# The first stage of a two-block kernel rebuilt: token weights as whole 4096-byte rows in eight slots, one bias product, a new order of VectorE, GpSimd and loads

## The chip, the cores and the metric

The kernel runs on all 8 cores of one Trainium2 chip (trn2). A core has TensorE (PE; its weight loads are listed as PEld), VectorE (DVE), ScalarE (ACT), GpSimd (POOL) and SyncE (SP), which here issues the loads. Cores 0 to 3 are one die, 4 to 7 the other. The metric is device time in microseconds (us) of the slowest core, median of the runs; lower is better.

## The reference, cut to what matters

Two transformer-like blocks run over 256 tokens of width 1024. The change lies in the first stage of the first block:

```python
c_act = jax.nn.silu(c)
mod = jnp.dot(c_act, ada_w[l]) + ada_b[l]
sh1, sc1, g1, sh2, sc2, g2 = jnp.split(mod, N_MOD, axis=-1)
h = modulate(rms_norm(x, norm1_g[l]), sh1, sc1)          # h * (1 + scale) + shift
z = jnp.einsum('bsd,de->bse', h, w_in[l]) + b_in[l]
mq, mk, mv, mo, mi, mf, aq, ak, av, ga, gb = jnp.split(z, split_points, axis=-1)
```

After it come the two mixers (an mLSTM and an attention with rotary positions), an output product, a gated feed-forward layer, and a second block with a state-space mixer and a layer of retrieved experts. None of that is touched. Everything is float32.

## The kernel before

Each core computes the last 32 tokens that it owns and carries along the tokens ahead of them, so all cores load the same weights. A float32 product is made of three products of float32r halves: a weight is split into `w_hi` (a cast on ACT) and `w_lo` (`raw - w_hi`, a subtraction of 128x512), the activations likewise into `h_hi` and `h_lo`.

Weights stream in **units** of 512 KB (128 partitions x 1024 float32), issued by SP in program order, each split in two **halves** of 512 columns. The first 16 units (`tok`) are the weights of the attention's q, k, v and the mLSTM's v: four blocks of 512 output columns, for eight chunks `kc` of the 1024 input features. Then come `gates` (1 unit) and `feat` (28 units), and so on. Raw units have four slots (`raw`), and four more in the arena (`raw_first`) for units 4 to 7 only. The split halves have four slots: ACT may cast half n when half n-4 has been used by PE.

In the first stage the halves run as `kc` outer, block inner: 32 halves, each used by 6 matmuls of 128x512 (two token tiles, three products). PE waits for `h_lo` of chunk kc, and then for the `w_lo` of each half. One tok unit holds a chunk of two blocks, so it is loaded as 256 rows of 2048 bytes (`load(..., 512)`).

The modulation needs `c_act @ ada_w`: 16 units of `ada` (8 for the shift, 8 for the scale) are multiplied and summed on DVE by one operation each (`ada_block`, 128x1024 with an accumulator). Chunk j of `h` needs ada blocks j and 8+j, `inverted(j)` (x times the inverse root mean square), four small ACT steps (`first_h(j)`), and `first_h_lo(j)` on DVE.

What sets the order of the work:

- **SP** issues ada j, ada 8+j and two tok units for each j, after c, positions, bias, columns of constants, x and the mask; one queue, so the loads land in this order. From unit 8 a tok load waits until both halves of the unit in its slot have been lowered.
- **POOL** writes the constants, then makes `w_lo` of all halves up to unit 60 (`lower_weights`, L737).
- **DVE** runs `ada_block`, `first_h_lo`, `inverted` in turns (L1281 to L1298), with the rotary angles (`angles`, L1242) behind turn 1 and the attention masks (`masks`, L1263) behind turn 2. Behind the last turn it runs three more ada blocks, and then turns q and k by their angles (the rope, L1308 to L1312), which empties the four banks of PSUM `psD`; then the gates' rows (L1314 to L1330) and the convolution of the mLSTM's q and k (L1353 on).
- **ACT** casts the halves (L804) and runs `first_h` between them.
- **PE** puts the bias into eight banks ahead of the stage, by two products each (upper and lower half of the bias, 4 rows).

```python
            for kc in range(KC):
                load_ada(ada[kc])
                load_ada(ada[KC + kc])
                for pair in range(0, TOK_BLOCKS, 2):
                    load(tok_chunks[:, pair:pair + 2, kc // 2, kc % 2 * 512:kc % 2 * 512 + 512], 512)
```

Of the kernel before, what the change touches and what calls it, by code (L numbers as in the profile page):

```python
# [29 lines left out]
P = 128  # L30
T = 256
# [54 lines left out]
UNITS = sum(n for _, n in STREAM)  # L86
SLOTS = 4
# [130 lines left out]
def two_mixers_program(nc, x, c, c_2, pos, valid_in, cols_in, bias_tok, pool_w, keys, ada, ada2, gates, tok, feat, proj,  # L218
                       wout, gateup, down, dt, xbc, own_units, expert_down, expert_up, out):
    with ExitStack() as ctx:  # L220
# [58 lines left out]
        def temp(*shape):  # L279
# [3 lines left out]
            for s in shape:  # L283
# [11 lines left out]
        bias_hi, bias_lo = [at_place(n, ARENA + BIAS_AT + at, 512, F32R)[:, :]  # L295
                            for n, at in (("bias_hi", 512), ("bias_lo", 1024))]
# [28 lines left out]
        def raw_half(n):  # L325
            at = n % 8 * HALF
            return (raw_first if 8 <= n < 16 else raw)[:, at:at + HALF]
# [210 lines left out]
        own_full = [(full, 1) for full in loaded_once]  # L538
# [47 lines left out]
        def _(sp):  # L586
            sp.dma_start(c_one, c[:, :]).then_inc(sem("c_in"), 16)
            sp.dma_start(pos_i[:, :], pos[:, :]).then_inc(sem("pos_in"), 16)
            sp.dma_start(bias_rows[0:TOK_BLOCKS, 0:512], bias_tok[:, :]).then_inc(sem("bias_in"), 16)
            sp.dma_start(cols[:, :], cols_in[:, :]).then_inc(sem("cols_in"), 16)  # L590
            for z in range(2):
                sp.dma_start(xT[:, 4 * z:4 * z + 4, :], x[:, 4 * z:4 * z + 4, :]).then_inc(sem(f"x_in{z}"), 16)
            sp.dma_start(valid[:, :], valid_in[:, :]).then_inc(sem("valid_in"), 16)
            units, adas = Count(), Count()

            def load(src, width=1024):

                n = units.n
                units.n += 1
                if n >= 2 * SLOTS:  # L600


                    v = 2 * (n - (SLOTS if n >= 3 * SLOTS else 2 * SLOTS)) + 2
                    sp.wait_ge(lo_ready, v)
                own_place = SLOTS <= n < 2 * SLOTS
                dst = (raw_first if own_place else raw)[:, n % SLOTS * 1024:(n % SLOTS + 1) * 1024]
                if width < 1024:
                    dst = dst.rearrange("p (a n) -> p a n", n=width)
                sp.dma_start(dst, src).then_inc((raw_first_full if own_place else raw_full)[n % SLOTS], 16)
# [11 lines left out]
            tok_chunks = tok.rearrange("(b q) p n -> p b q n", b=TOK_BLOCKS)  # L621
            for kc in range(KC):
                load_ada(ada[kc])
                load_ada(ada[KC + kc])
                for pair in range(0, TOK_BLOCKS, 2):
                    load(tok_chunks[:, pair:pair + 2, kc // 2, kc % 2 * 512:kc % 2 * 512 + 512], 512)
# [86 lines left out]
        def _(pool):  # L713
# [12 lines left out]

            halves = Count()
# [13 lines left out]
            for first, n in ((0, DVE_FIRST), (DVE_LAST, UNITS - DVE_LAST)):  # L741
                halves.n = 2 * first
                if first:

                    pool.wait_ge(lo_ready, halves.n)
                lower_weights(n)
# [25 lines left out]
        def _(act):  # L772
# [9 lines left out]
            act.wait_ge(sem("bias_in"), 16)  # L782
            rows = slice(0, TOK_BLOCKS)
            nc.scalar.copy(bias_hi[rows, :], bias_rows[rows, 0:512]).then_inc(sem("bias_hi"), 1)
# [7 lines left out]
            def split_half():  # L792
# [6 lines left out]
                if 8 <= n < 16 and n % 2 == 0:  # L799
                    act.wait_ge(raw_first_full[n // 2 % SLOTS], 16)  # L800
                elif n % 2 == 0:
                    at = 16 * (n // 8 + (1 if n < 8 else 0))
                    act.wait_ge(raw_full[n // 2 % SLOTS], at)
# [54 lines left out]
            act.wait_ge(sem("c_banks"), 2)  # L858
            for k in range(2):
                own(nc.scalar.copy(c_row[:, 0, k * 512:(k + 1) * 512], c_banks[:, k * 512:(k + 1) * 512]))  # L860
            act.sem_inc(sem("c_kept"), 1)
# [25 lines left out]
            for j in range(KC):  # L887
# [3 lines left out]
                if j == 3:  # L891
                    act.wait_ge(sem("angles"), 1)
# [237 lines left out]
        def _(dve):  # L1130
# [111 lines left out]
            def angles():  # L1242
# [6 lines left out]
                for k, quarter in ((0, 0.25), (1, 0.0)):  # L1249
# [6 lines left out]
                    if quarter:  # L1256
                        own(V.tensor_scalar(r, r, 1.5707963267948966, None, ALU.add))
# [1214 lines left out]
```

## Time and profile before

| | us |
|---|---|
| median of 3 runs (683.08 to 687.82) | 684.46 |
| the profiled execution, whole | 688.94 |
| its slowest core (core 5), first to last instruction | 687.1 |
| its fastest core (core 1) | 675.4 |
| first stage on core 5: first tok product to first `gates` product | 26.39 to 90.15 |

The trace is of core 5 unless a group says otherwise. Times count from the first instruction of the core. An engine is busy when it works on an instruction; loads are listed by their issue on SP, with the time until they land. A wait is put down to the instruction that ended it.

### The profile page before, as it was taken

Reading aid. Unit: us, or ns where it says so; the run is one execution under the profiler, and the core shown is the slowest. Engines: PE = TensorE matmul, PEld = TensorE weight load, DVE = VectorE, ACT = ScalarE, POOL = GpSimd, SP = SyncE. Lnnn points to the kernel's source line nnn. Section 1 sums busy time; section 2 is a strip of 40 time slices with the busy share of each in tenths; the row PEclk is TensorE's granted clock in tenths of the full one; section 3 lists DMA queues with packets and bytes.
Section 4 is the critical chain, followed back from the end, with each engine's and each line's share of the span. In section 5 each row is a group of like instructions: output and inputs, shape, how many; then the busy total and the mean of one; then the engine's idle time right before and its main releaser. Section 6 shows DMA issues by size and latency. Waiting matters only on the chain. (4 is left out here: it accounts for less than half of the span.)

```text
span 687.1 us, 10600 instructions; the slowest of 8 cores (675.4 to 687.1 us)
## 1 busy us (share of the span) xinstructions
PE 577.2 (84%) x3982; PEld 492.5 (72%) x3982; DVE 492.9 (72%) x995; ACT 302.8 (44%) x589; POOL 278.4 (41%) x219
## 2 busy tenths in 40 slices
PE   5679899999998989999999999999999870085086
PEld 2457699989997889999999999999976440021022
DVE  3788588999694868888898887775986468904612
ACT  4446475686747544655555554444654120000000
POOL 1569788577587862000000000012940017777400
PEclk9988788888888989999999999998999885589578
DMA  7995977498665788499999999969989819999980
GB/s 195 295 271 162 281 224 248 134 297 274 211 220 180 246 302 249 144 339 334 328 315 324 307 318 334 328 200 326 305 280 352 310 40 319 336 328 338 318 283 17
DMA packets 52365, 182.29 MB, mean 265 GB/s; under 512 B 5717, under 2 KB 6101, under 8 KB 52186
## 3 DMA queue, kind: packets, MB, share of 16 engines
q1 hardware_dynamic: 43098, 148.05, 66.9%
q0 software_dynamic: 9216, 33.56, 14.8%
q8 instruction: 32, 0.52, 0.3%
q14 instruction: 19, 0.16, 0.1%
HBM read 181.46 MB, written 0.13 MB: 264 GB/s over the span
## 5 line engine op out<-in xcount | busy, mean ns | idle before, releaser
L737 POOL TENSOR_TENSOR w_lo<-raw,w_hi 128x512 fp32r<-128x512 f32 x136 | 199.3, 1485 | 285.7 <-ACT w_hi L804 283.8
L804 ACT CAST w_hi<-raw 128x512 fp32r<-128x512 f32 x268 | 163.9, 621 | 171.3 <-PE psD L1855 118.1
L1150 DVE SCALAR_TENSOR_TENSOR arena<-arena 128x1024 f32<-128x1024 f32 x87 | 126.4, 1460 | 9.5 <-DMA arena<-ada 8.6
L1163 DVE TENSOR_TENSOR w_lo<-raw,w_hi 128x512 fp32r<-128x512 f32 x132 | 89.4, 689 | 31.8 <-ACT w_hi L804 31.2
L1855 PE MATMUL psD<-h_hi,w_hi 128*128 128x256 f32 x368 | 107.3, 291 | 5.3 <-DVE h_lo L1220 3.3
L1858 PE MATMUL psD<-h_lo,w_hi 128*128 128x256 f32 x368 | 106.4, 289 | 0.0
L1859 PE MATMUL psD<-h_hi,w_lo 128*128 128x256 f32 x368 | 106.4, 289 | 0.0
L1855 PE MATMUL psA<-h_hi,w_hi 128*128 128x256 f32 x336 | 101.0, 301 | 2.9 <-POOL w_lo L737 2.8
L2350 PE MATMUL psA<-arena 128*32 128x512 f32 x128 | 47.6, 687 | 61.5 <-DVE arena L1808 59.6
L1859 PE MATMUL psA<-h_hi,w_lo 128*128 128x256 f32 x336 | 99.0, 295 | 0.0
L1858 PE MATMUL psA<-h_lo,w_hi 128*128 128x256 f32 x336 | 99.0, 295 | 0.0
L2350 PEld LDWEIGHTS psA<-arena 128*32 128x32 f32 x128 | 12.0, 120 | 96.6 <-issue 54.8
L1855 PEld LDWEIGHTS psD<-h_hi,w_hi 128*128 128x128 f32 x368 | 73.4, 199 | 6.6 <-DVE h_lo L1220 4.0
L1855 PEld LDWEIGHTS psA<-h_hi,w_hi 128*128 128x128 f32 x336 | 69.4, 207 | 6.2 <-POOL w_lo L737 3.0
L1858 PEld LDWEIGHTS psD<-h_lo,w_hi 128*128 128x128 f32 x368 | 73.5, 200 | 0.0
L1859 PEld LDWEIGHTS psD<-h_hi,w_lo 128*128 128x128 f32 x368 | 73.4, 199 | 0.0
L1858 PEld LDWEIGHTS psA<-h_lo,w_hi 128*128 128x128 f32 x336 | 69.6, 207 | 0.0
L1859 PEld LDWEIGHTS psA<-h_hi,w_lo 128*128 128x128 f32 x336 | 69.6, 207 | 0.0
L1803 DVE SCALAR_TENSOR_TENSOR arena<-arena,own_map 128x1024 f32<-128x1024 f32 x32 | 38.9, 1247 | 32.4 <-DMA arena<-expert_down,expert_ids 32.2
L764 POOL DMA_INDIRECT arena<-expert_down,expert_ids x32 | 30.3, 946 | 64.5 <-DVE expert_ids L1759 56.2
L1855 PE MATMUL psD<-f_hi,w_hi 128*128 128x256 f32 x176 | 49.9, 283 | 0.3 <-issue 0.3
L1858 PE MATMUL psD<-f_lo,w_hi 128*128 128x256 f32 x176 | 50.0, 284 | 0.0
(406 smaller groups left out, 1099.6 us busy)
## 6 DMA issues: line engine op xcount, KB each, us to landing
arena<-ada SPq DMA_DIRECT2D x96, 512.0 KB, 7.0
raw<-gateup SPq DMA_DIRECT2D x44, 512.0 KB, 7.0
arena<-own_units SPq DMA_DIRECT2D x30, 512.0 KB, 9.2
raw<-feat SPq DMA_DIRECT2D x28, 512.0 KB, 4.9
raw<-down SPq DMA_DIRECT2D x22, 512.0 KB, 6.7
raw<-tok SPq DMA_DIRECT2D x12, 512.0 KB, 15.8
base_slots<-own_units SPq DMA_DIRECT2D x12, 512.0 KB, 8.6
raw<-xbc SPq DMA_DIRECT2D x10, 512.0 KB, 6.1
```

Of the source, the lines that this page charges most:

```text
L737: nc.gpsimd.tensor_tensor(w_lo[:, s * HALF:(s + 1) * HALF], raw_half(n), w_hi[:, s * HALF:(s + 1) * HALF].bitcast(F32), ALU.subtract).then ...
L764: nc.gpsimd.indirect_dma_start(peer_rows[:, n % PEER_SLOTS, :], None, (expert_down, expert_up)[kind], bass.IndirectOffsetOnAxis(ap=expert_ ...
L804: nc.scalar.copy(w_hi[:, n % SLOTS * HALF:(n % SLOTS + 1) * HALF], raw_half(n)).then_inc(hi_ready, 1)
L1150: V.scalar_tensor_tensor(out=block, in0=block, scalar=1.0, in1=c_row[:, which, :] if c is None else c, op0=ALU.mult, op1=ALU.mult, accum_o ...
L1163: V.tensor_tensor(w_lo[:, w], raw[:, n % 8 * HALF:(n % 8 + 1) * HALF], w_hi[:, w].bitcast(F32), ALU.subtract).then_inc(lo_ready, 1)
L1803: V.scalar_tensor_tensor(out=row, in0=row, scalar=1.0, in1=h_tok, op0=ALU.mult, op1=ALU.mult, accum_out=dots[:, tile, k:k + 1]).then_inc(s ...
L1855: first = mm(o, w[0], m[0], start=start, stop=False, skip_group_check=True)
L1858: mm(o, w[0], m[1], start=False, stop=False, skip_group_check=True)
L1859: return mm(o, w[1], m[0], start=False, stop=stop, skip_group_check=True)
L2350: last = mm(b[q:q + OWN, :], coef_sel[:, tile, k, :], row[:, z * HALF:(z + 1) * HALF], start=tile == 0 and k < TILE_HEADS, stop=tile == PA ...
```

## The change

- **Loads.** A tok unit is now loaded as it lies: 128 rows of 4096 bytes, holding one block for two chunks. Four units (a group) serve two chunks; groups alternate between `raw` and `raw_first`, so tok units have eight slots. A unit of group 2 or 3 waits for the second half of the unit in its slot. The order of issue is new: x right behind c, then bias (twice), constants, and whole groups of ada and tok; positions and mask come behind the first tok group.
- **DVE** now makes `w_lo` of the 32 tok halves (`lower_half`), copies `c_act` out of PSUM (before: ACT), and hands angles and masks to **POOL**, which makes `w_lo` from `gates` on. In DVE's order one half stands behind each ada block. The three ada blocks that stood ahead of the rope stand behind it.
- **Bias.** Upper half on partitions 0 to 3, lower half on 32 to 35, zeros between: one product of 36 rows for a bank in place of two of 4. The upper half is cast by ACT behind its squares, the lower made by POOL.

```diff
         def raw_half(n):
+
+            if n < 2 * TOK_UNITS:
+                at = n % TOK_BLOCKS * 1024 + n // TOK_BLOCKS % 2 * HALF
+                return (raw_first if n // (2 * TOK_BLOCKS) % 2 else raw)[:, at:at + HALF]
...
+            sp.wait_ge(sem("eps_set"), 2)
+            for first in (0, LO_ROWS):
+                sp.dma_start(bias_rows[first:first + TOK_BLOCKS, 0:512], bias_tok[:, :]).then_inc(sem("bias_in"), 16)
...
+            def load_tok(src):
...
+                group, s = divmod(n, TOK_BLOCKS)
+                if group >= 2:
+
+                    sp.wait_ge(lo_ready, (2 * (group - 2) + 1) * TOK_BLOCKS + s + 1)
+                dst, full = (raw_first, raw_first_full) if group % 2 else (raw, raw_full)
+                sp.dma_start(dst[:, s * 1024:(s + 1) * 1024], src).then_inc(full[s], 16)
...
+            load_ada_pair(0)
+            load_tok_group(0)
+            sp.dma_start(pos_i[:, :], pos[:, :]).then_inc(sem("pos_in"), 16)
+            sp.dma_start(valid[:, :], valid_in[:, :]).then_inc(sem("valid_in"), 16)
+            load_ada_pair(1)
+            load_ada_pair(2)
+            load_tok_group(1)
+            load_ada_pair(3)
+            load_ada_pair(4)
+            load_tok_group(2)
+            for kc in (5, 6, 7):
+                load_ada_pair(kc)
+            load_tok_group(3)
             for n in range(3):
                 load_ada(ada[2 * KC + n])
             load(gates[0])
...
+            angles()
+            masks()
...
-            for first, n in ((0, DVE_FIRST), (DVE_LAST, UNITS - DVE_LAST)):
+            for first, last in ((TOK_UNITS, DVE_FIRST), (DVE_LAST, UNITS)):
...
+            ada_block(0, 0)
+            ada_block(0, KC)
+            dve.wait_ge(d_drained, D_AT["ssq1"] + 1)
+            own(V.reciprocal(rinv[:, :], rms[:, :]))
+            inverted(0)
+            lower_half()
+            first_h_lo(0)
+            ada_block(0, 1)
+            ada_block(0, KC + 1)
+            inverted(1)
             for j in range(KC):
-                ada_block(0, j)
...
+                lower_half()
+                if j + 2 < KC:
+                    ada_block(0, j + 2)
+                lower_half()
+                if j + 2 < KC:
+                    ada_block(0, KC + j + 2)
+                lower_half()
+                if j + 2 < KC:
+                    inverted(j + 2)
+                if j + 1 < KC:
+                    first_h_lo(j + 1)
+                    lower_half()
             norm_modulated.n = KC
...
+            for j in range(3):
+                ada_block(0, 2 * KC + j)
...
-                for part_ in (bias_hi, bias_lo):
-                    mm(b, block_r[rows, block:block + 1].broadcast_to([TOK_BLOCKS, P]), part_[rows, :],
-                       start=part_ is bias_hi, stop=False, skip_group_check=True)
+                rows = slice(0, LO_ROWS + TOK_BLOCKS)
+                mm(b, block_r[rows, block:block + 1].broadcast_to([LO_ROWS + TOK_BLOCKS, P]), bias_r[rows, :],
+                   start=True, stop=False, skip_group_check=True)
                 return b
```

SP's loads of the first stage, before (x2 and so on: that many in a row; `128x2x512` are the rows of 2048 bytes):

```order
L618 DMA arena<-ada 128x1024 x2
L609 DMA raw<-tok 128x2x512 x2
L618 DMA arena<-ada 128x1024 x2
L609 DMA raw<-tok 128x2x512 x2
L618 DMA arena<-ada 128x1024 x2
L609 DMA arena<-tok 128x2x512 x2
```

And in the change:

```order
L631 DMA arena<-ada 128x1024 x2
L610 DMA raw<-tok 128x1024 x4
L646 DMA pos_i<-pos 128x2
L647 DMA valid<-valid_in 128x256
L631 DMA arena<-ada 128x1024 x4
L610 DMA arena<-tok 128x1024 x4
L631 DMA arena<-ada 128x1024 x4
L610 DMA raw<-tok 128x1024 x4
L631 DMA arena<-ada 128x1024 x6
L610 DMA arena<-tok 128x1024 x4
```

Pairs of ada and tok became groups of four, and the last six ada units stand ahead of the last four tok units.

DVE in the middle of the stage, before: a turn (two ada blocks L1150, h_lo L1220, inverted L1240) with the masks behind it:

```order
L1150 SCALAR_TENSOR_TENSOR arena,mods<-arena 128x1024
L1220 TENSOR_TENSOR h_lo<-arena,h_hi 128x256
L1150 SCALAR_TENSOR_TENSOR arena,mods<-arena 128x1024
L1240 TENSOR_TENSOR arena<-xT,rinv 128x256
L1267 SCALAR_TENSOR_TENSOR mask_first<-valid,mask_ts 128x128
L1269 TENSOR_SCALAR mask_first<-mask_first 128x128
L1270 SCALAR_TENSOR_TENSOR mask_ts<-valid,mask_ts 128x256
L1272 TENSOR_SCALAR mask_ts<-mask_ts 128x256
```

In the change the same engine in the same place: the lowering of weight halves (L1235) around the ada blocks (L1222), inverted (L1318) and h_lo (L1292):

```order
L1235 TENSOR_TENSOR w_lo<-raw,w_hi 128x512 x2
L1222 SCALAR_TENSOR_TENSOR arena,mods<-arena 128x1024
L1235 TENSOR_TENSOR w_lo<-raw,w_hi 128x512
L1222 SCALAR_TENSOR_TENSOR arena,mods<-arena 128x1024
L1235 TENSOR_TENSOR w_lo<-raw,w_hi 128x512
L1318 TENSOR_TENSOR arena<-xT,rinv 128x256
L1292 TENSOR_TENSOR h_lo<-arena,h_hi 128x256
```

Four halves came into each turn, and angles and masks left it.

DVE at the end of the stage, before: the last h_lo, three ada blocks, the rope's first operations:

```order
L1150 SCALAR_TENSOR_TENSOR arena,mods<-arena 128x1024
L1220 TENSOR_TENSOR h_lo<-arena,h_hi 128x256
L1150 SCALAR_TENSOR_TENSOR arena,mods<-arena 128x1024 x3
L1308 TENSOR_TENSOR arena<-psD,arena 128x512
L1309 TENSOR_TENSOR psD<-psD,arena 128x512
```

In the change: the rope's last bank, the three ada blocks, the rows of the gates:

```order
L1358 TENSOR_TENSOR arena<-psD,arena 128x512
L1359 TENSOR_TENSOR psD<-psD,arena 128x512
L1361 TENSOR_TENSOR arena<-arena,psD 128x8x32
L1362 TENSOR_TENSOR arena<-arena,psD 128x8x32
L1222 SCALAR_TENSOR_TENSOR arena,mods<-arena 128x1024 x3
L1366 MEMSET late 16x256
L1370 TENSOR_SCALAR late<-psA,cols 4x256
```

The three blocks moved from ahead of the rope to between the rope and the gates.

## Rows read from the trace of the kernel before

**Rows 1.** Spans: core, time from first to last instruction, mean granted TensorE clock.

```profile
core 3: 683.6 us, clock 0.909
core 5: 687.1 us, clock 0.877
```

**Rows 2.** Timeline of PE: start, us, instruction, count, idle time before and its releaser.

```profile
26.39 0.79 PE L1855 MATMUL psD<-w_hi,h_hi 128*128 128x512 f32 x1 [5.90 <-DVE h_lo L1220]
...
31.43 0.40 PE L1855 MATMUL psA<-w_hi,h_hi 128*128 128x512 f32 x1
31.67 0.39 PE L1858 MATMUL psA<-w_lo,h_hi 128*128 128x512 f32 x1
...
88.84 0.43 PE L1858 MATMUL psA<-w_lo,h_hi 128*128 128x512 f32 x1
89.10 0.43 PE L1859 MATMUL psA<-w_hi,h_lo 128*128 128x512 f32 x1
...
90.15 0.30 PE L1855 MATMUL psA<-h_hi,w_hi 128*128 128x256 f32 x1
```

**Rows 3.** Waits, 0 to 100 us, and SP's own: who waited for whom, total us, times, longest.

```profile
PE psD L1855 <- DVE h_lo L1220: 13.9, 4, 5.9
DVE arena L1150 <- DMA arena<-ada: 8.6, 2, 4.6
...
SPq L609 <- POOL w_lo L737: 47.1, 14, 13.7
```

**Rows 4.** Busy time by stretch: PE, PEld, DVE, ACT, POOL, granted clock, DMA share, GB/s.

```profile
40.00:45.00 5.00, 1.19 (x6) 0.69 (x5) 4.86 (x8) 0.46 (x1) 2.47 (x2) 0.83 0.98 251
45.00:50.00 5.00, 5.00 (x12) 3.88 (x13) 2.34 (x5) 2.42 (x6) 3.37 (x2) 0.50 0.98 253
60.00:65.00 5.00, 4.38 (x16) 2.95 (x16) 4.66 (x5) 2.75 (x7) 5.00 (x4) 0.81 0.43 115
310.00:340.00 30.00, 30.00 (x252) 30.00 (x251) 26.12 (x49) 15.83 (x31) 0.00 (x0) 1.00 0.98 330
```

**Rows 5.** Costliest groups of the whole span: x count, busy us, mean ns, idle before.

```profile
L737 POOL TENSOR_TENSOR w_lo<-raw,w_hi 128x512 fp32r<-128x512 f32 x136 | 199.3, 1485 | 285.7 <-ACT w_hi L804 283.8
...
L1163 DVE TENSOR_TENSOR w_lo<-raw,w_hi 128x512 fp32r<-128x512 f32 x132 | 89.4, 689 | 31.8 <-ACT w_hi L804 31.2
```

**Rows 6.** The first two loads of ada and of tok: issue, and time to landing.

```profile
L618 SPq DMA_DIRECT2D arena<-ada x2: 550/611/672, 3.7 to 4.5; - x2
DMA to landing us min/median/max: 8.6/8.9/9.2
...
L609 SPq DMA_DIRECT2D raw<-tok x2: 797/1356/1915, 5.0 to 7.0; - x2
DMA to landing us min/median/max: 12.4/13.6/14.9
```

**Rows 7.** Timeline of DVE: an ada block, the reciprocal, h_lo, an ada block, rope, gates, convolution.

```profile
13.72 1.22 DVE L1150 SCALAR_TENSOR_TENSOR arena<-arena 128x1024 f32<-128x1024 f32 x1
...
16.01 1.75 DVE L1287 RECIPROCAL rinv<-rms 128x256 f32<-128x256 f32 x1
...
58.41 0.43 DVE L1220 TENSOR_TENSOR h_lo<-arena,h_hi 128x256 fp32r<-128x256 f32 x1 [2.84 <-ACT h_hi L883]
...
82.42 2.30 DVE L1150 SCALAR_TENSOR_TENSOR arena<-arena 128x1024 f32<-128x1024 f32 x1
...
86.88 0.68 DVE L1308 TENSOR_TENSOR arena<-psD,arena 128x512 f32<-128x512 f32 x1
...
95.38 0.42 DVE L1312 TENSOR_TENSOR arena<-arena,psD 128x256 f32<-128x256 f32 x1
...
99.94 0.19 DVE L1353 TENSOR_TENSOR psD<-psD,valid 128x21 f32<-128x21 f32 x1
```

**Rows 8.** Core 3, timeline of PE: the first `gates` product.

```profile
88.95 0.28 PE L1855 MATMUL psA<-h_hi,w_hi 128*128 128x256 f32 x1
```

**Rows 9.** Core 0, waits between 84 and 210 us.

```profile
PE psD L2069 <- DVE arena L1364: 4.5, 1, 4.5
```

## The prediction before the run

> **What bounds the kernel now.** I read the spans first: the slowest core of this execution is core 5 with 687.1 us, core 3 is next with 683.6 [rows 1]. Its 688.94 us as a whole are 1.8 more than the span and 4.5 over the median of 684.46, so I work out a difference on core 5 and take it from the median. Then I read PE's timeline, since the change ends where PE leaves the first stage: the tok products run from 26.39 to the first gates product at 90.15 [rows 2], 63.8 us. Thirty-two halves of six matmuls need far less. Starts lie 0.24 us apart while PE runs at its upper level (2.4 GHz, granted clock 1.00) and 0.26 late in the stage [rows 2], where the granted clock stands at 0.81 [rows 4]: 1.4 or 1.57 us for a half, 46 or 50 us in all. The rest is waiting and a halved clock. The waits tell for what: PE for `h_lo` 13.9 us, behind that DVE for ada loads 8.6, and SP 47.1 for POOL's `w_lo` before it may load on [rows 3]. In the busy time by stretch the DMA engines are 0.98 busy at 251 GB/s between 40 and 50 us, where 310 to 340 us shows 330 at the same share; between 60 and 65 they idle at 0.43 while POOL is busy for all 5.00 us [rows 4]. So the stage is bound in turns by slow loads, by DVE's turn and by POOL. From 90.15 to the end, 597 us, nothing is touched but three DVE operations at the border.
>
> **What the change costs and gives.** *Load.* A unit is 524,288 bytes. At 330 GB/s it takes 1.6 us, at 251 GB/s 2.1 [rows 4]. The nearest rows in the stage itself: the first two ada units land at 3.7 + 8.6 = 12.3 and 4.5 + 9.2 = 13.7, 1.4 us apart; the first two tok units, rows of 2048 bytes, at 17.4 and 21.9, 4.5 apart [rows 6]. All rows will be of 4096 bytes, so I take 1.6 and keep 1.4 and 2.1 for the rivals. That the row length does it is what these rows suggest; a rule speaks against it.
>
> The Trainium skill, "DMA: Bandwidth & Descriptors", section "Why small descriptors are slow (HBM only)", charges some 3 cycles for a packet beside one for each 32 bytes. By that page a row of 2048 bytes takes 67 cycles and two of them 134 against 131 for one of 4096, an estimate of 2% saved. The rate would then stay near the 251 GB/s of the stretch, and the sum would be that of the third case below; the landings 4.5 and 1.4 us apart stand against it.
>
> *When things land.* The second ada unit loses only the mask (128 KB, 0.4 us) ahead of it: 13.3. From there at 1.6 each in the new order, with 0.4 for the mask: tok 0 to 3 14.9 to 19.7; ada 1, 9, 2, 10 21.7 to 26.5; tok 4 to 7 28.1 to 32.9; ada 3, 11, 4, 12 34.5 to 39.3; tok 8 to 11 to 45.7; ada 5, 13, 6, 14, 7, 15 47.3 to 55.3; tok 12 to 15 56.9 to 61.7. The slots' waits on lowered halves all end earlier than this, so the 47.1 us of SP go.
>
> *DVE's turn.* It gains four subtractions of 128x512, 0.69 us each where DVE does them now against 1.49 on POOL [rows 5], and keeps two ada blocks (1.22 alone, 2.30 at 82.42 with POOL at work), one `h_lo` (0.43) and one `inverted` of the same shape [rows 7]. Neighbours overlap a little, so I count 0.65, 1.2 and 0.35: 4 x 0.65 + 2 x 1.2 + 2 x 0.35 = 5.7 us. By the full rows it is 6.1, 2 us more over six turns. POOL no longer runs 128x512 operations beside it, so I take the row of 1.22.
>
> *The stage, followed on DVE.* It works in order, so a late ada block holds the halves behind it. The blocks of ada 0 and 8 end at 14.5, the reciprocal (1.75 [rows 7]) at 16.3, `inverted(0)` and half 0 at 17.3, `h_lo(0)` behind ACT's two steps at 18.0, where PE starts: 8.4 us earlier than now. Ada 1 and 9 end at 22.9 and 24.5, `inverted(1)` at 24.9. Turn 0 finds its loads there and ends at 30.6. Turn 1 lowers a half (31.2), waits for ada 3 (34.5) and ends at 39.6. Turn 2: 45.3. Turn 3 waits from 45.9 to 47.3 for ada 5 and ends at 52.4. Turn 4: 58.1, turn 5: 63.8, which hands PE the first half of chunk 6. Behind it DVE has only halves and one `h_lo` left, and PE sets the pace: 8 x 1.57 = 12.6, so the gates' product stands at **76.4** (75.0 at clock 1.00). That is 13.7 us ahead of core 5's 90.15, and 12.5 ahead of core 3's 88.95 [rows 8].
>
> *The three ada blocks behind the rope.* Now the rope starts at 86.88, its last operation ends at 95.8, and the convolution starts at 99.94, 9.8 behind the gates' product [rows 2, 7]. In the change the last half is lowered about 1.5 us after chunk 7 starts (76.4 - 6.3 + 1.5 = 71.6), the rope takes its 8.9 us to 80.5, the three blocks 3.6 to 6.9 us (1.2 or 2.3 each, as POOL lowers again by then), the gates' rows the 4.1 between 95.8 and 99.94: the convolution starts at 88.2 to 91.5, 11.8 to 15.1 behind the gates' product, 2.0 to 5.3 later than now. Queued behind it are PE's attention scores, which need the banks that it empties: on core 0 PE waits 4.5 us there [rows 9]. Bounds: 0, if the slack further on takes it up, and 5.3. I take 2.5, the middle.
>
> *Costed at nothing.* The 25 small operations of angles and masks move to POOL, where nothing else runs until half 32; even at the 1.49 us of its 128x512 subtraction [rows 5] they would end near 20 + 37 = 57, a few us behind the sine in ACT's turn 3 (about 52), and they are an eighth of that size or less in most cases. Without that cover ACT would stand still with the casts behind the sine. DVE's two copies of `c_act` and the sums of x lie ahead of the landing of ada. The bias (8 products fewer, one cast on ACT, one subtraction of 4 rows on POOL) lies in time in which PE waits for its first `h_lo`, 5.90 us now [rows 2]. Two bias loads in place of one are 8 KB more.
>
> *Sum.* -13.7 + 2.5 = -11.2 us on core 5, span 675.9; core 3 gets -12.5 + 2.5 = -10.0, 673.6, so core 5 stays the slowest. 684.46 - 11.2 = **673 us**.
>
> **The rivals.** *Faster still:* loads land 1.4 us apart as the first ada units do [rows 6]. Then turns 1 and 3 hardly wait, the gates' product stands near 73, and the later slack takes up the moved blocks: -17, 667 us. Against it: all cores load at full rate at once, and 310 to 340 us, where they do, shows 330 GB/s.
>
> *The rows don't load faster:* 2.1 us a unit, as 251 GB/s in the stage [rows 4]. Ada 13 and 14 land at 60 and 64, tok 15 at 76.4; its half is lowered at 77.7, and five halves follow: 85.5. That is -4.6 + 2.5 on core 5 and -3.4 + 2.5 on core 3: 682 to 683, no change that can be told. For it: the share is 0.98 there too, so the engines were not idle but slow; against it the landings above.
>
> *Slower:* the waits between halves bring PE's clock down. Between 40 and 45 us PE was busy for 1.19 of 5, and in the next 5 us the clock stands at 0.50 (1.2 GHz, the lower level), 12 matmuls in 5.00 us [rows 4], 2.5 us a half. The new order has gaps of the same kind: 6 us behind half 0 and 3 in turn 1. While DVE paces (turns 0 to 3) a slow PE costs little. If the clock stays at 0.50 from turn 4 on, the stage ends at 52.4 + 16 x 2.5 = 92.4, and with the moved blocks the kernel takes 684.5 + 2.2 + 2.5 = 689; it decides against the change from some 11 of the last 16 halves on. Against it: DVE's turn of 5.7 leaves PE at 5.4 to 6.3 of work almost no gap from turn 4 on, and in the stretch of 60 to 65 us, with PE busy 4.38 of 5, it stands at 0.81 and not at 0.50 [rows 4].
>
> **How the numbers follow.** A measurement tells about 1%, 6.8 us, from no change: 677.6 and 691.3 are the borders. My forecast has 0.55, with its own range of 669 to 680 (clock 1.00 at the end -1.4, the moved blocks 0 to 5.3, DVE's full rows +2). Faster still 0.17, rows no faster 0.20, slower 0.08. Below 664 and above 684 there is about 0.2, most of it above. Faster by over 1%: four fifths of the first case and all of the second, 0.61. Slower by over 1%: the last case's end, 0.06. Within 1%: the rest, 0.33.
>
> **What the profile would show.** Right: tok loads landing 1.6 us apart; SP's wait on `w_lo` nearly gone; PE's first tok product near 18; DVE's subtraction at 0.69 in the stage; new waits of PE for DVE's `w_lo`, the longest behind half 0 and in turn 1, where DVE waits for ada; the gates' product near 76; the convolution 12 to 15 behind it; everything later moved as a whole. Wrong: loads 2 us apart or more; DVE's ada blocks at 2.3 in the middle of the stage; the clock at 0.50 in chunks 4 to 7; a PE that waits longer behind the convolution than the 5.3 allowed; or a stretch behind the stage that ends at its old time.

## The result and the profile after

The median fell from 683.8 us to **677.0 us** (four runs of each, 676.3 to 677.1 after; 684.46 was the median of the first three runs before): a ratio of 0.989, with a 95% interval of 0.986 to 0.993. The prediction was 673, with a range of 669 to 680 for its own case and about 0.8 of the chances between 664 and 684. In part of the executions of most kernels here the cores of one die show a lower granted clock and end 10 us or more later; the times and ratios leave these out, and where few or none were left (E5, E8, E9; E3's profiled execution is a slow one too), means over cores, or the cores that kept their clock, stand beside.

Spans of the changed kernel's profiled execution (676.3 us as a whole), which answer to [rows 1]:

```profile
core 3: 670.2 us, clock 0.910
core 5: 674.5 us, clock 0.915
```

PE's timeline on core 5, which answers to [rows 2]: start, us, instruction, idle time before and its releaser.

```profile
19.08 0.79 PE L1908 MATMUL psD<-w_hi,h_hi 128*128 128x512 f32 x1 [1.57 <-DVE h_lo L1292]
...
24.97 0.80 PE L1908 MATMUL psD<-w_hi,h_hi 128*128 128x512 f32 x1 [2.96 <-DVE w_lo L1235]
...
37.44 0.79 PE L1908 MATMUL psA<-w_hi,h_hi 128*128 128x512 f32 x1 [3.04 <-DVE w_lo L1235]
...
77.52 0.28 PE L1908 MATMUL psA<-h_hi,w_hi 128*128 128x256 f32 x1
...
93.79 0.36 PE L1908 MATMUL psD<-h_hi,w_hi 128*128 128x256 f32 x1 [3.63 <-POOL w_lo L812]
```

The stage runs from 19.08 to 77.52, where it ran from 26.39 to 90.15. It has two gaps of 3 us, both of them waits for a `w_lo` of DVE. The last row is new: 16 us behind the stage PE stands still for 3.63 us, for a `w_lo` that POOL makes of the `feat` weights. The waits from 0 to 100 us and SP's own, which answer to [rows 3]:

```profile
DVE arena L1222 <- DMA arena<-ada: 7.0, 4, 3.9
...
DVE h_lo L1292 <- ACT h_hi L955: 6.6, 4, 2.2
...
ACT late L972 <- DVE late L1377: 5.5, 1, 5.5
...
PE psD L1908 <- POOL w_lo L812: 4.1, 2, 3.6
...
PE psD L1908 <- DVE w_lo L1235: 3.8, 2, 3.0
...
SPq L610 <- DVE w_lo L1235: 25.0, 8, 9.5
```

Of PE's 13.9 us for `h_lo` the 1.57 ahead of the stage are left, and SP waits 25.0 us for DVE's `w_lo` where it waited 47.1 for POOL's. Busy time by stretch, with the columns of [rows 4]:

```profile
12.00:60.00 48.00, 39.06 (x125) 29.43 (x126) 36.54 (x65) 23.90 (x49) 15.82 (x25) 0.91 1.00 329
...
40.00:45.00 5.00, 5.00 (x16) 3.87 (x16) 5.00 (x10) 1.29 (x3) 0.00 (x0) 0.64 1.01 349
45.00:50.00 5.00, 5.00 (x24) 4.14 (x23) 3.22 (x8) 3.82 (x8) 0.00 (x0) 1.00 0.97 290
60.00:65.00 5.00, 5.00 (x23) 4.14 (x23) 5.00 (x10) 3.41 (x8) 0.00 (x0) 1.00 1.01 355
```

The loads now run at a share of 1.00 from 12 to 60 us. The kernel before has this in the first stretch:

```profile
12.00:60.00 48.00, 34.78 (x114) 26.23 (x115) 36.73 (x60) 23.63 (x47) 28.49 (x18) 0.91 0.90 266
```

So where did the time go? From the timelines of all eight cores, as means: the first `gates` product came at 87.4 us before and at 75.7 after, **11.7 us sooner** (core 5: 90.2 to 77.5). From there to the first `proj` product (the product that takes up the two mixers' results) it took 122.3 us before and 126.3 after: **4.0 us were given back** in a stretch in which only three DVE operations moved. That makes -7.7, where the median fell by 6.8. The rest of the kernel, which no edit here touches, took 470.6 us before and 468.1 after on the mean; I credit those 2.5 us to neither kernel, as this part varies by more from run to run (465.9 to 471.5 in the runs below).

### The profile page after: what moved, and what is told of

Read it like the earlier page. It is cut to its first block and busy times, and to the rows that moved or that the text cites. A ratio compares the mean times of both kernels' runs of the same rounds, so it can differ in the third digit from the quotient of the medians.

```text
span 674.5 us, 10597 instructions; the slowest of 8 cores (667.4 to 674.5 us)
## 1 busy us (share of the span) xinstructions
PE 557.9 (83%) x3974; PEld 478.2 (71%) x3974; DVE 496.7 (74%) x1008; ACT 300.1 (45%) x587; POOL 247.3 (37%) x214
## 3 DMA queue, kind: packets, MB, share of 16 engines
q0 software_dynamic: 9216, 33.56, 15.1%
## 5 line engine op out<-in xcount | busy, mean ns | idle before, releaser
L812 POOL TENSOR_TENSOR w_lo<-raw,w_hi 128x512 fp32r<-128x512 f32 x112 | 162.4, 1473 | 296.2 <-ACT w_hi L877 293.5
L877 ACT CAST w_hi<-raw 128x512 fp32r<-128x512 f32 x260 | 158.2, 618 | 156.9 <-PE psD L1908 100.9
L1222 DVE SCALAR_TENSOR_TENSOR arena<-arena 128x1024 f32<-128x1024 f32 x87 | 121.4, 1403 | 7.8 <-DMA arena<-ada 7.0
L1235 DVE TENSOR_TENSOR w_lo<-raw,w_hi 128x512 fp32r<-128x512 f32 x148 | 100.7, 693 | 31.7 <-ACT w_hi L877 30.9
L1908 PE MATMUL psA<-h_hi,w_hi 128*128 128x256 f32 x336 | 98.5, 293 | 5.3 <-POOL w_lo L812 5.1
L1911 PE MATMUL psA<-h_lo,w_hi 128*128 128x256 f32 x336 | 96.3, 287 | 0.0
L1912 PE MATMUL psA<-h_hi,w_lo 128*128 128x256 f32 x336 | 96.3, 287 | 0.0
L1908 PEld LDWEIGHTS psD<-h_hi,w_hi 128*128 128x128 f32 x368 | 72.4, 197 | 11.2 <-issue 4.4
L2401 PEld LDWEIGHTS psA<-arena 128*32 128x32 f32 x128 | 11.7, 119 | 95.6 <-issue 51.5
L1908 PEld LDWEIGHTS psA<-h_hi,w_hi 128*128 128x128 f32 x336 | 65.7, 196 | 9.0 <-POOL w_lo L812 5.6
L1911 PEld LDWEIGHTS psA<-h_lo,w_hi 128*128 128x128 f32 x336 | 65.8, 196 | 0.0
L1912 PEld LDWEIGHTS psA<-h_hi,w_lo 128*128 128x128 f32 x336 | 65.7, 196 | 0.0
L1908 PE MATMUL psD<-f_hi,w_hi 128*128 128x256 f32 x176 | 49.9, 283 | 0.3 <-issue 0.3
```

Source lines behind the costliest of these rows:

```text
L812: nc.gpsimd.tensor_tensor(w_lo[:, s * HALF:(s + 1) * HALF], raw_half(n), w_hi[:, s * HALF:(s + 1) * HALF].bitcast(F32), ALU.subtract).then ...
L877: nc.scalar.copy(w_hi[:, n % SLOTS * HALF:(n % SLOTS + 1) * HALF], raw_half(n)).then_inc(hi_ready, 1)
L1222: V.scalar_tensor_tensor(out=block, in0=block, scalar=1.0, in1=c_row[:, which, :] if c is None else c, op0=ALU.mult, op1=ALU.mult, accum_o ...
L1235: V.tensor_tensor(w_lo[:, w], raw_half(n), w_hi[:, w].bitcast(F32), ALU.subtract).then_inc(lo_ready, 1)
L1908: first = mm(o, w[0], m[0], start=start, stop=False, skip_group_check=True)
L1911: mm(o, w[0], m[1], start=False, stop=False, skip_group_check=True)
```

## The experiments

All are edits of the changed kernel. The means are over the eight cores of the profiled execution: the first `gates` product, and the time from it to the first `proj` product.

| run | edit | gates | to proj | time, us |
|---|---|---|---|---|
| before | | 87.4 | 122.3 | 683.8 |
| after | | 75.7 | 126.3 | 677.0, ratio 0.989 [0.986, 0.993] |
| E1 | three ada blocks into turns 6 and 7 | 74.8 | 120.6 | 669.1 to 671.3, ratio 0.979 [0.972, 0.985] |
| E2 | the blocks ahead of the rope | 74.9 | 125.0 | 672.5, 677.2 |
| E10 | ACT's exponential later | 74.9 | 125.1 | 670.9, 672.7 |
| E3 | units of two blocks, 2048-byte rows | 82.4 | 126.4 | ratio 1.003 [0.999, 1.007] |
| E9 | rows written in two pieces | 76.0 | 126.9 | cores 0 to 5 end at 668.4 to 678.3 |
| E12 | half rows read | 76.4 | 126.2 | 673.7, 674.3 |
| E4 | POOL lowers, DVE makes the angles | 85.1 | 125.0 | ratio 1.004 [1.000, 1.008] |
| E8 | DVE lowers and makes the angles | 78.4 | 126.3 | 677.2 |
| E5 | ada 3, 11 sooner | 75.2 | 127.1 | cores 0 to 5 end at 663.9 to 670.9 |
| E6 | E1 and E5 | 75.4 | 120.5 | 668.9, 672.3 |
| E7 | E6, and ada 5, 13 sooner | 73.8 | 121.8 | 668.3 to 669.5, ratio 0.980 [0.977, 0.983] |
| E11 | E7's loads, the blocks in turn 7 | 73.9 | 122.4 | 668.4 to 672.2, ratio 0.983 [0.978, 0.988] |

As the rest of the kernel varies by some us, one or two times do not tell 3 us apart (E12 with 673.7 and 674.3, the same stretches as the changed kernel); the two stretches do.

### What was given back: E1, E2, E10

The chain shows in three timelines of the changed kernel, core 5. DVE, the first moved ada block, the row operation that the exponential needs (L1377), the convolution:

```profile
82.73 2.31 DVE L1222 SCALAR_TENSOR_TENSOR arena<-arena 128x1024 f32<-128x1024 f32 x1
...
90.94 0.41 DVE L1377 SCALAR_TENSOR_TENSOR late<-late 4x256 f32<-4x256 f32 x1
...
92.14 0.19 DVE L1405 TENSOR_TENSOR psD<-psD,valid 128x21 f32<-128x21 f32 x1
```

ACT, the exponential and the casts that stand behind it:

```profile
91.38 0.41 ACT L972 ACTIVATE late<-late 4x256 f32<-4x256 f32 x1 [5.50 <-DVE late L1377]
91.70 1.12 ACT L877 CAST w_hi<-raw 128x512 fp32r<-128x512 f32 x2
```

The three blocks hold the rows on DVE until 90.94, ACT stands at its exponential for 5.50 us with the casts of `feat` queued behind it, POOL has nothing to lower, and PE runs dry at 90 us. The rival is that the `feat` loads were late.

**E1**, the blocks in the last two turns, where DVE waits for ACT:

```diff
                 lower_half()
                 if j + 2 < KC:
                     ada_block(0, KC + j + 2)
+                if j >= KC - 2:
+                    ada_block(0, 2 * KC + 2 * (j - KC + 2))
                 lower_half()
                 if j + 2 < KC:
                     inverted(j + 2)
+                if j == KC - 2:
+                    ada_block(0, 2 * KC + 1)
...
-            for j in range(3):
-                ada_block(0, 2 * KC + j)
```

> The three ada blocks 16 to 18 leave their place behind the rope and stand in the last two turns of the stage, where DVE waits for ACT (16 and 17 in turn 6, 18 in turn 7). Theory: what the change gave back behind the stage, some 4 us from the first gates product to the first proj product, comes from these blocks, because they hold the gates' rows on DVE, ACT waits 5.5 us for that at its exponential, and the casts of feat that PE needs are queued behind it on ACT. Then ACT's wait goes, PE's wait of 3.6 us for w_lo near 90 us goes, the first gates product stays near 77.5 on core 5, and the kernel takes 677.0 - 4 = 673 (672 to 674.5). Rival: PE waits there because the feat loads were issued late, SP being held by POOL's w_lo; then the wait stays and the time is 676 to 678.

The stretch fell from 126.3 to 120.6 us and the time to 670 (0.979); the two ratios' intervals just don't meet. ACT's wait, from 0 to 100 us on core 5, and the convolution on DVE:

```profile
ACT late L972 <- DVE late L1379: 0.9, 1, 0.9
```

```profile
84.71 0.19 DVE L1407 TENSOR_TENSOR psD<-psD,valid 128x21 f32<-128x21 f32 x1
```

From 74 to 100 us PE has no wait left that its timeline marks. The convolution begins 10.0 us behind the gates' product (74.7), as before the change (9.8 [rows 2, 7]), where it was 14.6. The theory holds, and the 4 to 6 us were free to be had: the blocks at 1.22 us each, before POOL starts, in place of 2.31. All eight cores say the same: between the two products PE's waits for POOL's `w_lo` sum to 5.1 to 6.1 us on cores 0 to 3 before (2.8 on cores 4 to 7, whose clock was lower), 9.0 to 9.3 after and 5.1 to 5.2 in E1.

**E2**, the blocks ahead of the rope, as in the kernel before:

```diff
             norm_modulated.n = KC
+            for j in range(3):
+                ada_block(0, 2 * KC + j)
 
             dve.wait_ge(sem("trig"), 1)
...
-            for j in range(3):
-                ada_block(0, 2 * KC + j)
```

> The three ada blocks stand ahead of the rope again, as in the kernel before; all else is the changed kernel. Theory: it is not the move that costs, but that the blocks stand ahead of the gates' rows at all: the rows come as late as in the changed kernel (three blocks and the rope lie ahead of them in either order), ACT waits as long, less up to 1 us for a block that runs before POOL starts, and the emptying of the rope's banks comes 4 to 7 us later, so that PE may wait for a bank too: 676 to 679. Rival, the prediction's term: the move itself cost 2.5 us; then undoing it gives 677.0 - 2.5 = 674.5 or, with the 4 us that were measured, 673.

Undoing the move returns 1.3 of the 4.0 us in the stretch. One of two times is near the theory's, one is the rival's, so the times alone don't decide; the waits do. PE, core 5:

```profile
79.58 0.39 PE L1908 MATMUL psD<-h_hi,w_hi 128*128 128x256 f32 x1 [1.10 <-DVE arena L1364]
...
90.65 0.36 PE L1908 MATMUL psD<-h_hi,w_hi 128*128 128x256 f32 x1 [2.17 <-POOL w_lo L812]
```

A bank of the rope is late by 1.10, and the wait for `w_lo` is still there. So it is not the move alone. In the kernel before, POOL lowered the last halves and DVE ran these blocks from 81.28 on: they ended, and the rope began, at 86.88, ahead of the gates' product at 90.15 [rows 2, 7]. Now DVE lowers the last half itself and comes to blocks and rope together only 3.7 us before the gates' product (71.70 to 75.4 here), in either order.

**E10** leaves the blocks behind the rope and alters ACT's order alone:

```diff
-            qk_bias(0)
-            log1p_exp(0, lambda: qk_bias(1))
-            for j in range(2, 8):
+            for j in range(3):
+                qk_bias(j)
+            log1p_exp(0, lambda: qk_bias(3))
+            for j in range(4, 8):
```

> The three ada blocks stay behind the rope as in the changed kernel; ACT alone is altered: the exponential of the gates' rows, for which it waits 5.5 us, stands behind the casts and biases of q and k 2 and 3 (two feat units later). Theory: it is ACT, in order, standing at the exponential with the casts behind it that lets PE run dry. Then with DVE as late as before, PE's waits for w_lo of 0.5 and 3.6 us near 88 to 94 us go, and the stretch from the gates' product to proj is 122 to 124 us in place of 126.3 (mean of the cores); time 673 to 675. Rival: the late convolution itself holds PE (its banks come late, whatever ACT does): then the wait moves to the fifth unit of q and k and the time stays at 676 to 678.

PE, core 5:

```profile
95.17 0.39 PE L1909 MATMUL psD<-h_hi,w_hi 128*128 128x256 f32 x1 [3.95 <-DVE arena L1417]
```

On every core PE's waits for `w_lo` fell from 9.0 to 9.3 us to 6.0, so ACT's stand does let PE run dry, as the theory said. But a wait of 3.95 for a bank that the late convolution (L1417) empties came in its place, the rival's mechanism. The stretch gained 1.2 of the 2 to 4 us that the theory gave, while both times lie at or under what the theory expected. DVE was not as late as before, though, but later, by this edit's own doing:

```profile
91.24 0.80 DVE L1383 TENSOR_SCALAR late<-late 4x256 f32<-4x256 f32 x1 [1.75 <-ACT late L972]
```

DVE's next operation on the rows now waits 1.75 us for the exponential, and the convolution stands behind it: 17.2 us behind the gates' product on the mean, where it was 14.6. So E10 does not show what the late convolution costs by itself. E1, which takes the blocks off DVE's path, ends both waits.

### Why the loads are faster: E3, E9, E12

```diff
...
-                sp.dma_start(dst[:, s * 1024:(s + 1) * 1024], src).then_inc(full[s], 16)
+                dst = dst.rearrange("p (s z n) -> p s z n", s=TOK_BLOCKS, z=2)[:, s % 2 * 2:s % 2 * 2 + 2, s // 2, :]
+                sp.dma_start(dst, src).then_inc(full[s], 16)
...
+                for half in range(2):
+                    for pair in range(0, TOK_BLOCKS, 2):
+                        load_tok(tok_chunks[:, pair:pair + 2, q, half * 512:half * 512 + 512])
...
```

> The tok weights are loaded again as rows of 2048 bytes, two blocks of one chunk in a unit; the eight slots, the order of ada and tok, DVE and POOL stay as in the changed kernel. Theory of the prediction: the row length makes the loads fast (1.6 us a unit against 2.1), so the 16 tok units land 2.0 to 2.1 us apart, the last near 62.7 + 16 x 0.45 = 70, the gates' product near 84 and the kernel takes about 683. Rival, by the Trainium skill, DMA: Bandwidth & Descriptors, section Why small descriptors are slow (HBM only), worked out to 2% for these rows: the units land 1.6 to 1.65 us apart and the time stays at 677, or 1 us under it, as a chunk's halves now come first; what was slow before was then the order and the waits of SP.

**E3** came out as the prediction's theory said: gates at 82.4, no gain over the kernel before. The last tok unit lands at 70.9 on the mean of the cores, against 62.4 in the changed kernel. But a unit had changed in three ways: short rows, half of each row read, and two blocks in one unit. **E9** keeps the reads and their order and only splits each row where it is written:

```diff
...
-                sp.dma_start(dst[:, s * 1024:(s + 1) * 1024], src).then_inc(full[s], 16)
+                dst = dst.rearrange("p (z s n) -> p s z n", z=2, s=TOK_BLOCKS)[:, s, :, :]
+                sp.dma_start(dst, src.rearrange("p (z n) -> p z n", z=2)).then_inc(full[s], 16)
...
```

> The changed kernel with one thing altered: a tok unit is read as it lies (one block, two chunks, the same addresses in the same order), but its two halves go to places 8192 bytes apart in the slots, so each row is written as two pieces of 2048 bytes. The run with rows of 2048 bytes also changed what a unit holds. If the piece's size is what slows the loads, the tok units land 2.0 to 2.3 us apart as they did there, the mean gates' product is near 82 and the time near 682. If it was the jump between addresses in memory, or the order, they land 1.5 to 1.6 apart as in the changed kernel, gates near 76, 677.

**E12** reads half rows of one block at a time:

```diff
...
-                sp.dma_start(dst[:, s * 1024:(s + 1) * 1024], src).then_inc(full[s], 16)
+                for at in (0, HALF):
+                    sp.dma_start(dst[:, s * 1024 + at:s * 1024 + at + HALF], src[:, at:at + HALF]).then_inc(full[s], 16)
...
```

> The changed kernel with each tok unit loaded by two loads in place of one: first the 512 columns of its even chunk, then those of its odd chunk, to the same places as before. Each load so reads half of every 4096-byte row, that is 2048 bytes and a jump of 2048, of one block alone; in the run with 2048-byte rows a unit read such half rows of two blocks, in the run with split rows the reads were whole. If reading half rows with jumps is what slows the loads, two loads together take 2.0 to 2.3 us, as the units of the first run did, the mean gates' product is near 82 and the time near 682. If not, they take 1.55 to 1.7, gates 76 and 677, and the cause is that one transfer goes back and forth between two blocks, or the order of the halves.

The stretch from 12 to 60 us on core 5, in E3, E9 and E12 (columns of [rows 4]):

```profile
12.00:60.00 48.00, 35.10 (x116) 25.66 (x117) 33.95 (x60) 21.50 (x44) 14.20 (x25) 0.89 0.97 298
```

```profile
12.00:60.00 48.00, 38.42 (x122) 28.36 (x123) 35.58 (x63) 23.22 (x47) 14.49 (x25) 0.93 1.01 323
```

```profile
12.00:60.00 48.00, 38.28 (x128) 28.44 (x129) 36.66 (x66) 24.52 (x50) 14.09 (x25) 0.96 1.00 318
```

Split rows move 323 GB/s, half rows 318, whole rows 329; only the units of two blocks fall to 298. The first four tok units, which no wait of SP holds, say it most clearly. Issue to landing on core 5, first in the changed kernel, then in E3 and in E9:

```profile
DMA to landing us min/median/max: 10.8/11.5/12.4
```

```profile
DMA to landing us min/median/max: 8.9/11.9/16.1
```

```profile
DMA to landing us min/median/max: 10.6/12.0/13.2
```

From the landing of the second ada unit to that of the fourth tok unit it takes 6.3 to 7.3 us on cores 0 to 5 in the changed kernel, 6.3 to 7.0 in E9, 5.8 to 7.0 in E12 and 9.1 to 11.7 in E3: 2.3 to 2.9 us a unit against 1.4 to 1.8. Over all four groups, counted from the ada unit that lands ahead of each, a tok unit takes 1.52 us in the changed kernel, 1.60 in E9, 1.62 in E12 and 2.22 in E3 (means of the cores). So neither the size of the piece nor the jump over half a row slows a load by more than some per cent here. What is left is that the old unit's rows go back and forth between two blocks, which lie 2 MB apart (four units) in memory. That this is the cause was argued by leaving the others out; a unit of two blocks with whole rows was not tried. E3 also has the halves of a chunk first, but the first four units can't feel that.

### What the swap of DVE and POOL is worth: E4, E8

**E4** undoes the swap (POOL lowers all tok halves, angles and masks go back to DVE behind turns 1 and 2) and keeps loads, slots and bias:

```diff
-            angles()
-            masks()
...
-            for first, last in ((TOK_UNITS, DVE_FIRST), (DVE_LAST, UNITS)):
+            for first, last in ((0, DVE_FIRST), (DVE_LAST, UNITS)):
...
```

> POOL makes w_lo of the tok halves again and DVE the angles and masks (behind turns 1 and 2, as in the kernel before); loads, slots, bias and the place of the three ada blocks stay as in the changed kernel. Theory: the swap carries much of the gain: two ada blocks at 2.3 and h_lo and inverted at about 1.5 make DVE's turn some 7.3 us against 5.7, POOL's four subtractions 5.2 to 6.0, so that eight turns end near 84 to 86, and the kernel takes 683 to 686. Rival: the loads carry it, and PE's own 1.4 us a half is the pace in either case: gates near 78 to 80, the kernel 677 to 680.

Gates at 85.1, as the theory said. The groups of the stage (18 to 85 us, core 5: count, busy us, mean ns, idle before):

```profile
L777 POOL TENSOR_TENSOR w_lo<-raw,w_hi 128x512 fp32r<-128x512 f32 x16 | 26.4, 1671 | 9.9 <-ACT w_hi L843 9.9
...
L1188 DVE SCALAR_TENSOR_TENSOR arena<-arena 128x1024 f32<-128x1024 f32 x14 | 22.6, 1637 | 6.4 <-DMA arena<-ada 6.4
...
L1284 DVE TENSOR_TENSOR arena<-xT,rinv 128x256 f32<-128x256 f32 x7 | 10.4, 1487 | 0.0
```

The same operations in the changed kernel (18 to 78 us):

```profile
L1222 DVE SCALAR_TENSOR_TENSOR arena<-arena 128x1024 f32<-128x1024 f32 x14 | 17.7, 1266 | 7.0 <-DMA arena<-ada 7.0
L1235 DVE TENSOR_TENSOR w_lo<-raw,w_hi 128x512 fp32r<-128x512 f32 x15 | 10.5, 716 | 0.0
...
L1318 DVE TENSOR_TENSOR arena<-xT,rinv 128x256 f32<-128x256 f32 x7 | 3.0, 427 | 0.0
```

`inverted` takes 1487 ns beside POOL's subtractions and 427 without them. The Trainium skill, SBUF — State Buffer, section "SBUF: two separate sides", says that a VectorE operation with two inputs in SBUF and a GpSimd operation that reads SBUF hold one pair of ports by turns, each for its whole instruction. These rows agree: the small operation comes out longer by 1.06 us, less than one subtraction of POOL (1.67).

So the new loads and their order without the swap bring the gates' product 2.3 us forward (87.4 to 85.1), and the swap with the new order but units of two blocks (E3) 5.0; together they bring 11.7. Each removes a bound behind which the other stands.

**E8** leaves the lowering on DVE and brings angles and masks back beside it, to the same places as E4.

> Angles and masks stand on DVE again behind turns 1 and 2, as in the kernel before; POOL has nothing to do until the gates' halves; all else is the changed kernel. The prediction costed this edit at nothing in its sum. In the kernel before the angles took 4.8 us of DVE and the masks up to 4. If DVE's turn is what PE waits for, they make the stage 3 to 6 us longer: 680 to 683. If PE's own pace or the loads hide them, the time stays at 676 to 678.

The gates' product is at 78.4, 2.7 us later than with the angles on POOL; the stage pays, by less than the 3 to 6 expected, and the time of 677.2 us, one execution, doesn't show it. PE's wait for DVE's `w_lo` on psD, 16 to 80 us, core 5, stands at 7.1 in place of 3.8:

```profile
PE psD L1909 <- DVE w_lo L1200: 7.1, 3, 3.7
```

### The order of the loads: E5, E6, E7, E11

```diff
             load_ada_pair(2)
-            load_tok_group(1)
             load_ada_pair(3)
+            load_tok_group(1)
             load_ada_pair(4)
```

> One pair of ada units (3 and 11) is loaded ahead of the second tok group instead of behind it; all else is the changed kernel. Theory: DVE's wait of 3.9 us for ada 3 in turn 1 and PE's gap of 3.0 us behind it (37.4 on core 5) come from that order. In the new one ada 3 and 11 land at 28.7 and 30.4 and tok 4 to 7 at 32.0 to 36.5; the gap goes, the gates' product comes 2 to 4 us sooner, the time is 673 to 675. Rival: the stage is bound by the sum of the loads, whose last tok unit still lands near 62.7; the wait only moves to tok 4 to 7 or to ada 4, and the time stays at 676 to 678.

Gates at 75.2 against 75.7. DVE's waits for ada, 16 to 77 us, core 5:

```profile
DVE arena L1222 <- DMA arena<-ada: 6.9, 3, 3.4
```

They were 7.0: the wait moved, as the rival said. That fits an early part bound by the sum of the loads, as the last tok unit lands at 62.5, against 62.4.

> The load order of ada 3 and 11 ahead of the second tok group, and the three ada blocks 16 to 18 in the last two turns. If the two gains are separate they add: 670.65 less 2 to 4, 667 to 669. If the loads' sum bounds the stage, or ada 16 to 18 (the last to land, near 64 to 68) now hold DVE in turn 6, nothing is gained over the blocks alone: 670 to 672.

Gates at 75.4 and 668.9 and 672.3 us: nothing over E1.

> As the one before, and ada 5 and 13 ahead of the third tok group as well. Theory: DVE's waits in turns 2 and 3 go too, and PE is paced by its own 1.36 us a half from about 37 us on: gates near 72, 666 to 668. Rival: tok 8 to 11 land 3.2 us later (44 to 48) and PE waits for them in chunk 4: 669 to 672.

Gates at 73.8, 1.0 us before E1; the time, 668.9 in the middle, can't be told from E1's 670.0.

> The load order with ada 3, 11, 5 and 13 ahead, and the three ada blocks all in turn 7, one behind each lowered half, so that none waits for its load in turn 6 (1.1 us there) and PE's last gap of 0.7 us goes. If that gap counts, gates on the mean near 73 (73.8 with the blocks in turns 6 and 7) and 667 to 669. Rival: the rope begins up to 1.2 us later and the gates' rows with it, ACT waits for them again, and nothing is gained: 669 to 671.

E11 is no better than E7. The best versions, E1 and E7, stand at 0.979 and 0.980 of the kernel before, 7 to 8 us under the changed kernel.

## Why the prediction was right or wrong, point by point

- **The sum.** It forecast a gain of 11.2 us, and the two stretches show 7.7. Of the difference the stage's end on core 5 has 1.1, taking core 5's gain for that of all cores about 1, and the three ada blocks 1.5; the parts follow.
- **The stage's end** (76.4 on core 5): 77.5, and in it two errors partly cancel, by luck. Turn 5 ended at 66.1, 2.3 us later than worked out, mostly since DVE waited for ACT's `h_hi` in turns 2 and 3 (1.78 and 1.59 of the 6.6 us in four waits), which the sum left out. In turn 2 ACT casts the fourth half, which waits for PE, ahead of `first_h`; in turn 3 the sine of the angles with its table load, 51.03 to 52.64, stands there. Behind turn 5 the last eight halves ran at a granted clock of 1.00 and 1.36 us a half, not 0.81 and 1.57: 11.4 us in place of 12.6. The turns that wait for ada 1 and 3 stood where they were put, with gaps on PE of 3 us each; 6 were worked out for the first. The table load and the wait of turn 3, ACT and DVE on core 5:

```profile
51.03 1.28 ACT L965 ACT_TABLE_LOAD   x1
```

```profile
54.21 0.42 DVE L1292 TENSOR_TENSOR h_lo<-arena,h_hi 128x256 fp32r<-128x256 f32 x1 [1.59 <-ACT h_hi L955]
```

- **Taking core 5's difference from the median** cost about another 1 us. Core 5 was the latest of eight cores in the execution before (90.2, the mean 87.4), and it gained 12.6, the mean 11.7. The clock of 0.81 late in the stage [rows 4] was that of cores 4 to 7 in this one execution: from 55 to 70 us cores 0 to 3 stood at 1.00. So the 1.57 us a half that the prediction carried on to the end belonged to the execution and not to the kernel; cores 0 to 3 alone gained 12.0 (87.0 to 75.0).
- **The three ada blocks, +2.5.** The convolution came 14.6 us behind the gates' product, inside the 11.8 to 15.1 worked out, and the cost was 4.0, inside its bounds of 0 to 5.3. The term was mis-sized by taking the middle, the largest part of the miss. The step that failed is "Queued behind it are PE's attention scores". The scores' wait for the convolution did not grow: it is 3.0 us on every core, where it was 4.5 on cores 0 to 3 (core 0 in [rows 9]) and nothing on cores 4 to 7. What grew were PE's waits for `w_lo`, from 5.1 to 6.1 us on cores 0 to 3 to 9.0 to 9.3: ahead of the scores comes ACT's exponential with the casts of `feat` behind it. The price had a way round at no cost (E1). The scores' wait on core 5:

```profile
PE psD L2120 <- DVE arena L1416: 3.0, 1, 3.0
```

- **"That the row length does it is what these rows suggest"** failed. Units did land at 1.6 us (tok 1.5, ada 1.8 on the mean of the cores) and the last at 62.4, predicted 61.7. But with rows split into 2048-byte pieces they land 1.60 apart (E9). The rule that the prediction weighed against the row length, of the Trainium skill's page DMA: Bandwidth & Descriptors, section "Why small descriptors are slow (HBM only)", gave an estimate of 2%. The trace has 5% (1.60 against 1.52), far nearer to it than to the 30% that were put down to the rows; runs with the tok loads unaltered (E1, E2, E4, E8, E10) lie between 1.50 and 1.56, so 2% and 5% are hardly told apart. The forecast of the rate held, but not for the reason given: the change also stopped mixing two blocks in a unit, which is what E9 and E12 leave as the cause.
- **DVE's turn of 5.7 us** held: `h_lo` to `h_lo` in turn 5 takes 5.47 (59.72 to 65.19), and the swap carries most of the gain (E4).
- **"SP's wait on w_lo nearly gone"**: POOL's 47.1 are gone, but 25.0 for DVE came. They cost nothing, as the queue ahead never ran out (share 1.00 from 12 to 60 us).
- **Costed at nothing**: angles and masks on POOL held nobody up, and ACT's sine found them ready; but its 1.6 us on ACT are behind DVE's wait in turn 3, as shown above. On DVE angles and masks cost 2.7 us of the stage (E8). The bias and `c_act` were not tried alone.
- **Rivals.** A clock of 0.50 from turn 4 on did not come: on core 5 it stood at 0.64 from 40 to 45 us, behind the second gap, at 1.00 from 45 to 50, at 0.88 and 0.91 in the next two stretches of 5 us, and at 1.00 from 60 us on. Loads 1.4 us apart did not come either: from the second ada unit to the last tok unit 30 units took 49.9 us on the mean, 1.66 each. Loads that don't get faster were close to what two-block units would have given (E3: no change).

## What to carry to other kernels

A stall that is taken out of a stage comes back at its border if work that was hidden in it is left standing in front of what the next stage starts with: look at every engine whose queue stands behind the moved work, ACT's casts as well as the banks, and put the work where its engine already waits. When two bounds lie close together, undo each alone before the gain is credited to one. And take a difference from stretches on several cores, with each core's clock beside it, not from the latest core of one execution.

## What the hardware showed unexpectedly

A load whose rows alternate between two regions 2 MB apart took 2.3 to 2.9 us for 512 KB where a load of one region took 1.4 to 1.8, with all loads in flight and the same sizes of pieces (E3 against E9 and E12). Whether the distance or the going back and forth does it was not separated. The pieces' size alone, 2048 against 4096 bytes, made 5% at most.
